# The last two expert blocks: rows of both in separate PSUM banks, gate and up signalled apart, parts of the final norm and stores on other engines

**Profiler page.** One profiled execution on the slowest core, in us unless ns is written; L12 is line 12 of the kernel. 1 busy time (PEld: TensorE's weight loads), 2 busy tenths in 40 slices (PEclk: granted clock), 3 DMA queues, 4 the chain that ended last, 5 costly groups with the idle time before them and its releaser, 6 DMA issues. The chain is left out here.

```text
span 1430.9 us, 24529 instructions
## 1 busy us (share of the span) xinstructions
PE 1185.5 (83%) x8805; PEld 752.9 (53%) x8805; DVE 623.5 (44%) x1360; ACT 237.8 (17%) x657; POOL 204.4 (14%) x411
## 2 busy tenths in 40 slices
PE   5799999999999489878779999998985767657674
PEld 3575676666667255555456666555543434334342
DVE  2236645654664566433300000037764454454535
ACT  1122332232223044222200000010000000000001
POOL 3014522432453212000020000000000000000001
PEclk9799999999999699899989999998998888888887
DMA  7033353434232222334397358429999999999993
GB/s 206 21 89 92 88 150 98 113 90 126 86 89 62 63 53 64 116 118 147 88 244 187 84 136 292 192 85 375 423 428 424 426 426 427 425 426 426 425 428 145
DMA packets 161437, 299.97 MB, mean 210 GB/s; under 512 B 17603, under 2 KB 145059, under 8 KB 149075
## 3 DMA queue, kind: packets, MB, share of 16 engines
q1 hardware_dynamic: 158322, 294.00, 57.2%
q0 software_dynamic: 1424, 4.36, 1.2%
q10 hardware_dynamic: 1616, 0.55, 0.2%
HBM read 286.98 MB, written 11.90 MB: 209 GB/s over the span
## 5 line engine op out<-in xcount | busy, mean ns | idle before, releaser
L676 PE MATMUL psg<-stretch 128*128 128x336 f32 x512 | 159.7, 477 | 11.3 <-DVE h_sample_out L654 9.6
L676 PEld LDWEIGHTS psg<-stretch 128*128 128x128 f32 x512 | 103.6, 204 | 69.2 <-DVE h_sample_out L654 15.4
L1711 DVE TENSOR_TENSOR xtok<-xtok,psb 128x1024 f32<-128x1024 f32 (+1 forms) x99 | 117.7, 1217 | 25.1 <-PE psb L1986 25.0
L591 DVE SCALAR_TENSOR_TENSOR x_conv<-x_padded,conv_wh,x_conv 128x360 f32<-128x360 f32 x96 | 57.0, 594 | 100.9 <-ACT x_conv L540 90.0
L1961 PE MATMUL psb<-w_out_sb,stretch 128*32 128x256 f32 x640 | 56.5, 521 | 49.3 <-issue 28.6
L1986 PE MATMUL psb<-stretch,yT 32*128 32x256 f32 (+1 forms) x792 | 61.0, 407 | 30.0 <-DVE xtok L1711 27.9
L1560 DVE SCALAR_TENSOR_TENSOR w_merge<-w_merge,psb 128x336 f32<-128x336 f32 x16 | 7.3, 501 | 178.1 <-PE psb L1879 178.1
L685 PE MATMUL psg<-stretch 128*128 128x256 f32 (+1 forms) x384 | 84.5, 380 | 0.0
L1871 PE MATMUL psb<-stretch,w_merge 128*128 128x336 f32 x256 | 75.8, 456 | 7.8 <-DMA w_merge<-in_w_in 7.8
L1702 DVE SCALAR_TENSOR_TENSOR stretch<-stretch,psb 128x128 f32<-128x128 f32 x33 | 9.5, 287 | 166.2 <-ACT stretch L1533 166.2
L1961 PE MATMUL psb<-w_merge,stretch 128*32 128x256 f32 x768 | 56.3, 458 | 26.9 <-DMA w_merge<-in_w_exp_up 26.9
(11 more groups left out here) (461 smaller groups left out, 1928.2 us busy)
## 6 DMA issues: line engine op xcount, KB each, us to landing
w_gate_up<-in_w_exp_gate SPq DMA_DIRECT2D x11, 2048.0 KB, 32.0
w_gate_up<-in_w_exp_up SPq DMA_DIRECT2D x11, 2048.0 KB, 38.0
w_down<-in_w_exp_down SPq DMA_DIRECT2D x11, 2048.0 KB, 39.3
w_merge<-in_w_exp_gate SPq DMA_DIRECT2D x11, 2048.0 KB, 32.2
w_merge<-in_w_exp_up SPq DMA_DIRECT2D x11, 2048.0 KB, 38.1
w_merge<-in_w_exp_down SPq DMA_DIRECT2D x11, 2048.0 KB, 39.3
stretch<-in_w_exp_down SPq DMA_DIRECT2D x10, 2048.0 KB, 36.4
w_out_sb<-in_w_exp_gate SPq DMA_DIRECT2D x10, 2048.0 KB, 29.5
```

Of the source, the lines that this page charges most:

```text
L591: i = v.scalar_tensor_tensor(xc[:, m, :], xp[:, m, w:w + 360], S["conv_wh"][:, w, bass.ds(o, 1)], xc[:, m, :], ALU.mult, ALU.add)
L676: mm = pe.matmul(ps[m][:, 0:T], wg[:, k, P * m:P * m + P], S["xnT"][:, k, :], start=(k == 0), stop=(k == KT - 1))
L1711: return v.tensor_tensor(x, x, sc[0:r, :, c:c + 256], ALU.add)
```

**Starting point.**

| what | value |
|---|---|
| median of 3 runs (lowest, highest) | 1434.77 us (1433.96, 1434.97) |
| the profiled execution's own time | 1432.54 us |
| its span in the profile | 1430.9 us |
| TensorE busy in the span | 1185.5 us (83%) |
| VectorE busy | 623.5 us (44%) |
| weight traffic, 1345.40 to 1360.10 (one block) | 429 GB/s, DMA share 1.01 |
| the same, 1406.90 to 1416.30 | 24 GB/s, DMA share 0.06 |
| granted TensorE clock, 1406.94 to 1412.40 | 0.68 of full speed |
| add of a tile of 128x1024 to `xtok` (x99) | 1217 ns mean |
| GpSimd in the final norm: scale and add of a constant, tiles 0, 1, 2 | 0.19, 1.89, 1.28 us |
| GpSimd in the final norm: power, each tile | 0.55 us |

**Computes.**

```python
hb = jax.nn.silu(xb @ w_gate[e]) * (xb @ w_up[e])      # (rows, 1024) @ (1024, 512)
y  = (hb @ w_down[e]) * wr[:, None]                    # (rows, 512) @ (512, 1024)
h  = h + segment_sum(y, row_tok)
y_prompt, y_sample = rmsnorm(h, final_norm_g)          # x * rsqrt(mean(x*x) + eps) * g
```

**Modification.** Four banks hold the rows of the last two blocks: tiles 0 and 1 in halves of the banks 3 to 6, tile 2 in the halves of banks 1 and 2 (the other PSUM tensors move by a bank). The last expert's gate and up loads signal one semaphore each, and the last block multiplies all of gate, then all of up, then scatters the rows of block 31, then multiplies down. The last rows of all three tiles are scattered in one go; the second half of tile 2 waits until its first half has passed. Scaling by 1/1024 moves into ScalarE's square (scale 1/32), the constant of the norm is added on VectorE, GpSimd keeps the power. Two of the four stores are issued by ScalarE.

```diff
--- before.py
+++ after.py
@@ -1323,7 +1323,8 @@
 
         ps_all = ctx.enter_context(nc.psum_tensor("psb", [P, 8, 512], F32))
         ps = [ps_all[:, i, :] for i in range(8)]
-        px, php, sc = ps[0], [ps[1], ps[2]], ps_all[:, 3:7, :]
+        px, php, sc = ps[7], [ps[0], ps[1]], ps_all[:, 3:7, :]
+        last = [sc[:, :, 0:256], sc[:, :, 256:512], ps_all[:, 1:3, :].rearrange("p b (u c) -> p (b u) c", u=2)]
         ph, py = [t[:, 0:256] for t in php], [t[:, 256:512] for t in php]
         rl, rk01, rk2 = [ps[6], ps[7], ps[2]], ps[3], ps[6]
 
@@ -1341,7 +1342,8 @@
             sem(n) for n in ("order_ok", "spare_table_ok", "gate0_ps", "sel0_part_ok", "sel_ok", "xrow_ps", "xt_ok", "gu_ps",
                              "hth_ok", "ht_ok", "yb_ps", "yb_ev", "slot_rep_ok", "slot_bc_ps", "wsel_ok", "row_iota_ok",
                              "scatter_a_ps", "scatter_b_ps", "added_a", "added_b", "final_g_in", "h2_ok", "sent"))
-        out_ok = sem("out_ok")
+        out_ok, last_gate_in, last_up_in, last_ps, half_ps, ms3_ok = (
+            sem(n) for n in ("out_ok", "last_gate_in", "last_up_in", "last_rows_ps", "last_half_ps", "last_mean_square_ok"))
         (o_gu_in, o_dn_in, o_sel, o_xr, o_xt, o_gu, o_th, o_ht, o_y, o_ye, o_sa, o_ea, o_sb, o_eb) = (
             sem("spare_" + n) for n in ("gate_up_in", "down_in", "sel_ok", "xrow_ps", "xt_ok", "gu_ps",
                                         "th_ok", "ht_ok", "y_ps", "y_ev", "scatter_a", "added_a", "scatter_b", "added_b"))
@@ -1417,8 +1419,8 @@
             def load(p, e):
                 past = p - 2 + (p - 3 >= FULL)
                 sp.wait_ge(gu_ps, past)
-                load_gate(sp, A, S, p % 3, e, gu_in[p % 3])
-                load_up(sp, A, S, p % 3, e, gu_in[p % 3])
+                load_gate(sp, A, S, p % 3, e, last_gate_in if p == NE - 1 else gu_in[p % 3])
+                load_up(sp, A, S, p % 3, e, last_up_in if p == NE - 1 else gu_in[p % 3])
                 sp.wait_ge(y_ps, past)
                 load_down(sp, A, S, p % 3, e, dn_in[p % 3])
 
@@ -1444,11 +1446,8 @@
             yp = A["y_p"].rearrange("a s d -> (a s) d")
             sp.wait_ge(out_ok, 1)
             sp.dma_start(yp[0:112, :], S["xtok"][16:128, 0, :]).then_inc(sent, 16)
-            sp.wait_ge(out_ok, 2)
-            sp.dma_start(yp[112:240, :], S["xtok"][:, 1, :]).then_inc(sent, 16)
             sp.wait_ge(out_ok, 3)
             sp.dma_start(A["y_s"].rearrange("a s d -> (a s) d"), S["xtok"][0:64, 2, :]).then_inc(sent, 16)
-            sp.dma_start(yp[240:256, :], S["xtok"][64:80, 2, :]).then_inc(sent, 16)
             sp.wait_ge(sent, 64)
 
         @block.gpsimd
@@ -1486,9 +1485,7 @@
                 pool.wait_ge(ms_ok, t + 1)
                 pool.tensor_tensor(rst[0:r, t:t + 1], rst[0:r, t:t + 1], S["mhalf"][0:r, 0:1], ALU.pow).then_inc(rs_ok, 1)
             for t, r in enumerate(ROWS):
-                pool.wait_ge(ssq, 9 + t + 1)
-                pool.tensor_scalar(ss3[0:r, t:t + 1], ss3[0:r, t:t + 1], 1.0 / D, EPS, ALU.mult, ALU.add)
-                pool.drain()
+                pool.wait_ge(ms3_ok, t + 1)
                 pool.tensor_tensor(ss3[0:r, t:t + 1], ss3[0:r, t:t + 1], S["mhalf"][0:r, 0:1], ALU.pow).then_inc(rs_ok, 1)
 
         @block.scalar
@@ -1542,10 +1539,15 @@
 
             in_order(act, body, spare)
             for t, r in enumerate(ROWS):
-                act.wait_ge(*((h_ok, 1), (ea_ok, NSEQ_BLK), (h_ok, 2))[t])
-                act.activation(xsq[0:r, :], S["xtok"][0:r, t, :], ACT.Square,
+                act.wait_ge(h_ok, t + 1)
+                act.activation(xsq[0:r, :], S["xtok"][0:r, t, :], ACT.Square, scale=1.0 / 32,
                                accum_out=ss3[0:r, t:t + 1]).then_inc(ssq, 1)
                 act.drain()
+            yp = A["y_p"].rearrange("a s d -> (a s) d")
+            act.wait_ge(out_ok, 2)
+            act.dma_start(yp[112:240, :], S["xtok"][:, 1, :]).then_inc(sent, 16)
+            act.wait_ge(out_ok, 3)
+            act.dma_start(yp[240:256, :], S["xtok"][64:80, 2, :]).then_inc(sent, 16)
 
         @block.vector
         def _(v):
@@ -1825,16 +1827,16 @@
                     v.tensor_copy(sw_bc, sc[:, :, 0:T])
                     weigh(wsel[0], row_s, ws_ok)
                     weigh(wsel[1], row_s, ws_ok)
-                if not (static and b == NSEQ_BLK - 1):
-                    add_a(sa_ps, b, ea_ok)
+                add_a(sa_ps, b, ea_ok)
+                if static and b == NSEQ_BLK - 1:
+                    v.wait_ge(sb_ps, b)
+                    x = S["xtok"][0:ROWS[2], 2, :].rearrange("p (j d) -> p j d", j=4)
+                    v.tensor_tensor(x, x, last[2][0:ROWS[2], :, :], ALU.add).then_inc(eb_ok, 1)
                 if not (static and b >= NSEQ_BLK - 2):
                     pick(h, rel, sel_ok)
                 if not (static and b == NSEQ_BLK - 1):
                     add_b(sb_ps, b, eb_ok)
                     weigh(wsel[1 - h], row_s, ws_ok)
-                if static and b == NSEQ_BLK - 2:
-                    add_a(sa_ps, b + 1, ea_ok)
-                    add_b(sb_ps, b + 1, eb_ok)
 
             def spare(o):
                 pick(0, rel_o, o_sel)
@@ -1848,16 +1850,25 @@
             gathered(0, xr_ps, 1, xt_ok)
             quick(slice(0, 3), 1).then_inc(sel_ok, 1)
             in_order(v, body, spare)
-            v.wait_ge(sa_ps, NSEQ_BLK)
-            add(0).then_inc(h_ok, 1)
-            add(1).then_inc(ea_ok, 1)
-            v.wait_ge(sb_ps, NSEQ_BLK)
-            add(2).then_inc(h_ok, 1)
             v.wait_ge(g_in, 16)
+
+            def mean_square(t):
+                r = ROWS[t]
+                v.wait_ge(ssq, 9 + t + 1)
+                v.tensor_scalar(ss3[0:r, t:t + 1], ss3[0:r, t:t + 1], EPS, None, ALU.add).then_inc(ms3_ok, 1)
+
+            for t, r in enumerate(ROWS):
+                v.wait_ge(last_ps, 1 + t // 2)
+                x = S["xtok"][0:r, t, :].rearrange("p (j d) -> p j d", j=4)
+                v.tensor_tensor(x, x, last[t][0:r, :, :], ALU.add).then_inc(h_ok, 1)
+            mean_square(0)
+            mean_square(1)
             for t, r in enumerate(ROWS):
                 v.wait_ge(rs_ok, 6 + t + 1)
                 x = S["xtok"][0:r, t, :]
                 v.scalar_tensor_tensor(x, x, ss3[0:r, t:t + 1], fg[0:r, :], ALU.mult, ALU.mult).then_inc(out_ok, 1)
+                if t == 0:
+                    mean_square(2)
 
         @block.tensor
         def _(pe):
@@ -1987,21 +1998,56 @@
                                        start=True, stop=True)
                 mm.then_inc(done, 1)
 
+            def last_rows(h, done01, done2, n):
+
+                for t, js in ((0, range(4)), (1, range(4)), (2, (0, 2)), (2, (1, 3))):
+                    r = ROWS[t]
+                    if t == 2 and js[0] == 1:
+                        pe.wait_ge(half_ps, n)
+                    for j in js:
+                        q = slice(32 * j, 32 * j + 32)
+                        mm = pe.matmul(last[t][0:r, j, :], wsel[h][q, COL[t]:COL[t] + r], yr[h][q, :], start=True,
+                                       stop=True)
+                    if t == 2 and js[0] == 0:
+                        mm.then_inc(half_ps, 1)
+                    elif t:
+                        mm.then_inc((done01, done2)[t - 1], 1)
+
             def body(b, u, i):
                 h = u % 2
                 static = isinstance(b, int)
                 past = 0 if static and b <= FULL else 1
                 w, n = (u - past) % 3, 2 * i + (u - past) // 3
-                late = static and b >= NSEQ_BLK - 2
+                final = static and b == NSEQ_BLK - 1
                 pe.wait_ge(xt_ok, b + 1)
+                if final:
+                    for c in range(2):
+                        pe.wait_ge((last_gate_in, last_up_in)[c], 16)
+                        for k in range(KT):
+                            for j in range(4):
+                                mm = pe.matmul(ph[h][32 * j:32 * j + 32, P * c:P * c + P], xg[h][:, k, :],
+                                               w_gu[w][:, c, k, P * j:P * j + P], start=(k == 0), stop=(k == KT - 1))
+                    mm.then_inc(gu_ps, 1)
+                    pe.wait_ge(eb_ok, b - 1)
+                    pe.wait_ge(y_ev, b)
+                    pe.wait_ge(ws_ok, b)
+                    last_rows(1 - h, sa_ps, sb_ps, 1)
+                    pe.wait_ge(ht_ok, b + 1)
+                    pe.wait_ge(dn_in[w], 16 * n + 16)
+                    down(h, w, y_ps)
+                    pe.wait_ge(y_ev, b + 1)
+                    pe.wait_ge(ws_ok, b + 1)
+                    pe.wait_ge(ea_ok, b)
+                    pe.wait_ge(eb_ok, b)
+                    last_rows(h, last_ps, last_ps, 2)
+                    return
                 pe.wait_ge(gu_in[w], 32 * n + 32)
                 if static and b == 0:
                     gate_then_up(h, h, w, gate0_ps, gu_ps)
                 else:
                     gate_up(h, h, w, gu_ps)
```

(16 more changed lines are left out.)

**Effect.** Run time stayed within half a per cent, down by 0.36%.

| | kernel before | changed kernel |
|---|---|---|
| median (lowest, highest), 22 runs each | 1433.37 us (1430.77, 1442.20) | 1429.31 us (1425.24, 1435.05) |
| ratio to before, 95% interval | | 0.9964 (0.9951 to 0.9978) |
| span of the profiled execution | 1430.9 us | 1427.8 us |

By the ratio the changed kernel is faster by 0.36%, which of 1433.37 is 5.2 us (3.2 to 7.0); the two medians differ by 4.1 us. The same program measured again gave a ratio of 0.9975 (0.9956 to 0.9993), or 3.6 us (1.0 to 6.3). That the kernel is faster is clear from this; how much, the times leave open by some us.

What follows compares the result with a forecast made beforehand. The last 35 us were taken as bound by a chain from the last up weights' landing to the stores. Gains of 2.7 at the last scatter, 3.5 after the adds, 3.6 at the norm, plus 0.5 for stores gave 4.1: 1430.7 us, range 1429.0 to 1433.0.

Steps and rivals of the forecast that it cites:

- the weights would arrive at the old times: Last expert's loads: up still lands at 1405.6 and down at 1410.4, so nothing before 1405.6 can be won.
- the up half would take 2.7 us: TensorE, last block: up half takes 2.7, half the old row, ending near 1408.4 instead of 1412.3, 3.9 gained.
- VectorE's three adds of the block before would hold the last scatter: Last block: three adds of 1.2 run to about 1413.5, so last scatter at 1413.6 against 1416.34, gain 2.7.
- the previous block's rows, some 2.3, may stand before down: TensorE, last block: these 2.3 us precede down, which starts about 1410.8 instead of 1413.9, just behind its weights.
- Adds, norm, stores: Kernel's end: adds end 3.5 us sooner, last norm starts 3.6 sooner, last store adds 0.5, sum 4.1.
- a power may be held while VectorE norms a tile: Final norm: GpSimd's powers, 0.55 each, may wait while VectorE norms a tile.
- The way to the other side: Last block and norm: lower-clock up half, powers behind norms of 1.28; gain 2, 1432.8; 24% within 0.2%, 2% slower.

**Why the prediction was right in direction, and where its sum failed.**

**The main cause.** Before, TensorE reached the last block late: it waited in the scatters of block 31 (1.43 and 2.82 us) for VectorE to free their banks, began gate and up 1.4 us after the up weights had landed, did both in 5.4 us, at 0.50 of full clock for the first 2.1, and began down 3.5 us after down's weights had landed. With the change (gate and up of the last block signalled apart, the rows of block 31 scattered behind them, into bank halves of their own) it does the gate half before up lands, the up half in 1.95, and begins down 0.1 after its weights land. Banks and halves without the changes to norm and stores shortened the stretch from block 31's gate and up to the end of the span by 4.8 of 5.7 us. Neither suffices: with the halves alone the stretch was 41.4 against 41.3 before; with the banks, the norm and the stores but the gate half held back until up had landed it was 39.6 against 35.6.

**That the weights would arrive at the old times** was right: the transfers took 39.3 and 40.8 us against 39.9 and 41.1. What was left out is that the end now hangs on the last landing and before it did not, so that the gain varies with it, from 4.6 to 5.7 us.

**That the up half would take 2.7 us failed.** It was priced as half of the 5.38 that gate and up took together before. That row was one of a TensorE partly at 0.50 of full clock; in the changed kernel TensorE did the gate half and then stood still for 2.0, the clock stayed at 1.00, and the up half took 1.95. The trace of before held the warning, in the granted clock of 0.50 in the first 2.1 us of that multiply. The Trainium skill ("TensorE: Matmul & The Clock Gate", section "What's actually happening") says that the array drops to 1.2 GHz when it idles and rises to 2.4 GHz under sustained work. The traces agree: with the gate half held back until up had landed it was 0.50 after 4.31 us of idling, and 1.00 when TensorE was kept busy in that time with multiplies whose results are thrown away.

**That VectorE's three adds of the block before would hold the last scatter, so that it gains only 2.7, failed with it.** The adds were done at 1413.8 and ScalarE's copy of down's result at 1414.6; the scatter waited for the copy. Measured from the landing of down's weights, it came 3.4 us sooner than before (2.5 after the landing instead of 5.9). The hidden rows, the product of gate and up that down multiplies, were ready 0.8 us sooner after the up landing than forecast, nearly all of it the cheaper up half. In the forecast's own sum an up half of 1.95 takes the adds out of the way: down begins 0.1 after its landing, the scatter 2.4 behind it as before, at 1412.9 in place of 1413.6, and the gain is 4.8 in place of 4.1 (an estimate from the rows). The trace gives much the same: with the landing as in the trace of before (20.8 after block 31's start) the changed kernel's stretch is 20.83 + 15.74 = 36.6, a gain of 4.7. In the trace of the change there was little room: an up half of 2.7 would have ended the adds near 1414.5 (again an estimate), just ahead of the copy, since down landed 5.1 us after up and not 4.8 as forecast. The adds do hold the scatter when both halves come behind the landing: by 0.93 us with the gate half held back, and by 0.91 with the clock kept at 1.00.

**Where the size went.** The stretch was 5.7 us shorter, 1.6 more than the forecast's 4.1. Of this 0.9 is the earlier landing of down's weights, which moved by 1.1 us over the eight traces and is chance, and 0.7 the last scatter, which did not wait for the adds; what norm and stores differ from the forecast cancels.

**That the previous block's rows, some 2.3, may stand before down, with down just behind its weights,** was right: they took 2.29 and ended at 1411.1, a microsecond before the weights landed at 1412.1. They cost nothing.

**Adds, norm, stores.** The last three adds in a row gained 0.82 (forecast 0.8), the norm 0.33 (forecast 0.1), the stores 0.23 (forecast 0.5). With norm and stores alone the stretch shrank by 0.7. That a power may be held while VectorE norms a tile was right: the last power took 1.52 instead of 0.55 and ended 0.4 after the norm beside it. The Trainium skill ("SBUF — State Buffer", "Who interferes with whom") says that a VectorE instruction with two SBUF inputs contends with a GpSimd instruction that reads SBUF, and that the ports they share are locked exclusively; the norm reads two such tensors, and these 1.52 agree. The stores gave less because the small last one took 3.0 us to land, against 2.6 before. It now leaves from ScalarE and at the same time as SyncE's last store; which of the two makes it slower, no run separates.

**The way to the other side** that was thought strongest had an up half at the lower clock after idling and each power waiting behind a norm, which left a gain of 2. The last power did wait; the lower clock did not occur. It occurred when the gate half was held back until up had landed: 1434.41 us against 1433.99 before, no gain that can be measured in the time, and 1.7 us in the stretch.

**The time.** 1430.7 was forecast with a range from 1429.0 to 1433.0, on a time before of 1434.77. In the 22 runs the kernel before had 1433.37, 1.4 less. So the median, 1429.31, lies in the range partly by luck; 1433.37 times the ratio is 1428.2, below it. As a gain, the forecast's 4.1 us stands against 5.2 (3.2 to 7.0) by the ratio, 4.1 by the medians and 3.6 (1.0 to 6.3) in the second measurement: the times do not show that it was too small, the two traces of the changed kernel do, by about 0.6 us without the chance of the landing, as both have 15.7 us from that landing to the end. The range was built mainly upward, for a slow up half, and had no case in which TensorE ran faster than the row of before.

**What to carry to other kernels.**

At the end of a stream of weights, work out for each last transfer what stands between its landing and the multiply that needs it; work that needs only earlier transfers, and waits for free banks, belong in front of the landing, and one without the other may bring little: here the halves alone brought nothing, the banks without the gate half ahead about 1.0 of 5.7 us. Price a multiply by its granted clock as well as by its duration: if the old row was partly at the lower clock, and the change alters what TensorE does ahead of it, the old row may be too dear. Where spans of the same program differ by several us, compare from an event that both kernels reach by the same work.

**What was not expected of the hardware.**

- Useless matmuls paid where the gate half was held back until up had landed: 128 records thrown away in front of gate and up kept the granted clock at 1.00, where it was 0.50 for more than 4 us after 4.31 us of idling, and shortened the stretch from the start of gate and up in block 31 to the end from 39.6 to 37.8 us.
- The idle time just ahead does not by itself tell the clock. In the second trace of the changed kernel TensorE stood still for 2.84 us ahead of the up half and still had 1.00; in the kernel before it stood still for 2.82 us ahead of the last scatter of block 31 and had 0.50. What came first differs: in the changed kernel some 13 us of work with gaps of at most 0.6 us, in the kernel before an idle time of 1.43 us and only 1.15 us of work.
- The rate of the weight transfers fades long before the last one lands, as the GB/s of the trace after show, in slices of 1.775 us from 1360 on (the last figures belong to the stores). Down landed 5.1 us after up, at the end of that fading, and this is what the changed kernel now waits for:

```profile
GB/s 397 425 434 434 434 434 406 443 434 434 406 425 434 425 406 443 415 443 434 443 415 406 425 388 240 240 203 212 65 0 9 0 0 0 0 272 319 148 0 0
```

- The part of the program ahead of gate and up of block 31, the same work in every kernel here, ended between 1387.7 and 1396.5 us in the eight traces.
